# The end of a trunk-layer kernel: when the last expert adds the rows, loads its down weights and normalises the output

## The edit

Four things are changed, all in or after the last expert. (1) The running rows go into banks 0, 1, 2, 3, 6 and 7: two after each of the first two up quarters, one after the third, and one while the hidden product is awaited; the transposes and the down products use banks 4 and 5. (2) The down loads of groups 1 and 2 are split into two transfers each (tiles 3-4, 5-6 and 7-8, 9), each with a wait of its own. (3) Each scatter product waits only for its own half of the scaled rows, in the order 0, 2, 1, 3, 4, 5. (4) The last norm: VectorE takes statistics of each half as it is ready; tile 0 is normalised by ScalarE and then scaled and shifted by GpSimd; tiles 1 and 2 stay on VectorE, with the intermediate product kept in PSUM, and tile 2 is finished and stored in two halves.

```diff
+LAST_BANK = (0, 1, 2, 3, 6, 7)
+LAST_TURN = (4, 5, 4)
+LAST_ORDER = (0, 2, 1, 3, 4, 5)
+LAST_APART = ((1, 5), (2, 9))
...
-                    down(e, g)
-            for t in range(T):
-                sp.wait_ge(f_ready, t + 1)
-                dst = y_prompt[0] if t == 0 else y_sample[0, (t - 1) * P:t * P, :]
-                sp.dma_start(dst, x_r[:, t, :]).then_inc(stored, 16)
-            sp.wait_ge(stored, 16 * T)
+                    i0, i1 = DOWN_GROUPS[g]
+                    apart = [i for h, i in LAST_APART if last and h == g]
+                    down_rows(e, i0, *apart or (i1,), land_d[g])
+                    for i in apart:
+                        down_rows(e, i, i1, land_apart[LAST_APART.index((g, i))])
+
+            with sp.Fori(1, NE - 1) as e:
+                next_loads(e)
+            next_loads(NE - 1, last=True)
+            sp.wait_ge(f_ready, 1)
+            sp.dma_start(y_sample[0, 0:P, :], x_r[:, 1, :]).then_inc(stored, 16)
+            for w in range(2):
+                sp.wait_ge(f_last, w + 1)
+                cs = slice(w * BANK, (w + 1) * BANK)
+                sp.dma_start(y_sample[0, P:2 * P, cs], x_r[:, 2, cs]).then_inc(stored, 16)
+            sp.wait_ge(f_pool, 1)
+            sp.dma_start(y_prompt[0], x_r[:, 0, :]).then_inc(stored, 16)
+            sp.wait_ge(stored, 16 * (T + 1))
...
+            pool.wait_ge(ld_end, 32)
+            pool.wait_ge(f_norm, 1)
+            pool.tensor_tensor(x_r[:, 0, :], x_r[:, 0, :], l2g, ALU.mult).then_inc(f_norm, 1)
+            pool.wait_ge(f_norm, 2)
+            pool.tensor_tensor(x_r[:, 0, :], x_r[:, 0, :], l2b, ALU.add).then_inc(f_pool, 1)
...
-                    pe.matmul(banks[:, n, :], ident, x_r[:, t, dc * BANK:(dc + 1) * BANK],
+                    pe.matmul(banks[:, LAST_BANK[n], :], ident, x_r[:, t, dc * BANK:(dc + 1) * BANK],
...
+                    if last:
+                        pe.wait_ge(silu_done, e * 3 + 3)
+                        rows_so_far(((0, 1), (2, 4), (5,))[q])
...
-                pe.wait_ge(hid_done, e * 3 + (3 if last else 1))
-                if last:
-                    rows_so_far(range(3, 6))
-                else:
+                pe.wait_ge(hid_done, e * 3 + 1)
+                if not last:
                     pe.wait_ge(sel_ready, e * T + 2 * T)
                     gather((1, 0, 2)).then_inc(xe_done, 1)
                     pe.wait_ge(hid_done, e * 3 + 3)
                 for b, (i0, i1) in enumerate(FCH):
+                    if last and b == 0:
+                        rows_so_far((3,))
+                        pe.wait_ge(hid_done, e * 3 + 3)
+                    if last and b == 2:
+                        pe.wait_ge(hidt_cp, e * 3 + 1)
                     for i in range(i0, i1):
-                        x = pe.transpose(banks[:, b, (i - i0) * P:(i - i0 + 1) * P], hid_cols[:, i, :], ident)
+                        x = pe.transpose(banks[:, LAST_TURN[b] if last else b, (i - i0) * P:(i - i0 + 1) * P], hid_cols[:, i, :], ident)
...
-                    if last and g == 1:
-                        rows_so_far(range(3))
...
+                        if last and (g, i) in LAST_APART:
+                            pe.wait_ge(land_apart[LAST_APART.index((g, i))], 32)
...
-                    pe.wait_ge(y_cp, e * 2 + 2)
-                    for t in range(T):
-                        for dc in range(2):
-                            pe.matmul(banks[:, 2 * t + dc, :], selT[:, t * P:(t + 1) * P], yrow[:, dc * BANK:(dc + 1) * BANK],
-                                      start=False, stop=True, skip_group_check=True).then_inc(comb_done, 1)
+                    for n in LAST_ORDER:
+                        t, dc = divmod(n, 2)
+                        pe.wait_ge(y_cp, e * 2 + dc + 1)
+                        pe.matmul(banks[:, LAST_BANK[n], :], selT[:, t * P:(t + 1) * P], yrow[:, dc * BANK:(dc + 1) * BANK],
+                                  start=False, stop=True, skip_group_check=True).then_inc(comb_done, 1)
...
+                if t == 0:
+                    act.wait_ge(f_first, 1)
+                    act.activation(x_r[:, 0, :], banks[:, 0:2, :].rearrange("p w n -> p (w n)"), ACT.Identity, scale=s("rstd", 0, 1),
+                                   bias=s("nmr", 0, 1)).then_inc(f_norm, 1)
...
-                affine(x_r, t, l2g, l2b, sums).then_inc(f_ready, 1)
-
-            for t in range(T):
-                dve.wait_ge(comb_done, 6 * (NE - 1) + 2 * t + 2)
-                stats(t, sums).then_inc(f_var, 1)
-                if t == 0:
-                    final(0)
-            for t in range(1, T):
-                final(t)
+
+            def final_scale(t, cs):
+
+                b0 = LAST_BANK[2 * t]
+                z = banks[:, b0:b0 + 2, :].rearrange("p w n -> p (w n)")[:, cs]
+                link(dve.scalar_tensor_tensor(out=z, in0=z, scalar=s("mv", 2 * t, 2 * t + 1), in1=l2g[:, cs], op0=ALU.subtract, op1=ALU.mult))
+                return dve.scalar_tensor_tensor(out=x_r[:, t, cs], in0=z, scalar=s("rstd", t, t + 1), in1=l2b[:, cs],
+                                                op0=ALU.mult, op1=ALU.add)
+
+            final_half(0)
+            final_half(2)
+            final_half(1)
+            final_variance(0)
+            final_half(3)
+            final_rstd(0)
+            dve.tensor_scalar(s("nmr", 0, 1), s("mv", 0, 1), s("rstd", 0, 1), -1.0, ALU.mult, ALU.mult).then_inc(f_first, 1)
+            final_variance(1)
+            final_half(4)
+            final_half(5)
+            final_variance(2)
+            final_rstd(1)
+            final_scale(1, slice(0, D)).then_inc(f_ready, 1)
+            final_rstd(2)
+            for w in range(2):
+                final_scale(2, slice(w * BANK, (w + 1) * BANK)).then_inc(f_last, 1)
```

More of the change, by code:

```diff
@@ L450, in trunk_layer @@
         h2_first = sem("last_h2_first_half")
-        x_scaled = sem("x_scaled")
         mod2_cols = sem("second_mod_columns_ready")
@@ L470, in trunk_layer @@
         land_d = [sem(f"down_group{i}_loaded") for i in range(4)]
-        land_first = [sem(f"first_gate_row_group{k}_loaded") for k in range(2)]
+        land_apart = [sem(f"rows_apart{k}_loaded") for k in range(2)]
         first_used = sem("first_gate_half_quarters_used")
@@ L494, in trunk_layer @@
         f_std = sem("final_deviations")
-        f_ready = sem("final_rows")
+        f_first = sem("first_final_norm_ready")
+        f_norm = sem("first_final_rows_normalised_then_scaled")
+        f_pool = sem("first_final_rows")
+        f_ready = sem("second_final_rows")
+        f_last = sem("last_final_halves")
         stored = sem("outputs_stored")
@@ L592, in quarter, with down_rows @@
                 return reg(i * QUARTER, QUARTER).rearrange("p (k f) -> p k f", k=2)
+            def down_rows(e, i0, i1, land):
+                sp.dma_start(reg(DOWN0 + 2 * i0 * D, 2 * (i1 - i0) * D).rearrange("p (i d) -> p i d", d=D),
+                             w_down[0][e].rearrange("(p i) d -> p i d", p=P)[:, 2 * i0:2 * i1, :]).then_inc(land, 16)
             def down(e, g):
-                a, b = DOWN_GROUPS[g]
-                sp.dma_start(reg(DOWN0 + 2 * a * D, 2 * (b - a) * D).rearrange("p (i d) -> p i d", d=D),
-                             w_down[0][e].rearrange("(p i) d -> p i d", p=P)[:, 2 * a:2 * b, :]).then_inc(land_d[g], 16)
+                down_rows(e, *DOWN_GROUPS[g], land_d[g])
             def load_quarter(m, q):
@@ L603, in load_first @@
             def load_first(k):
[L604 to L608, removed]
+                sp.dma_start(first_columns[k], gate_up(0, 0, 0)[:, k, :]).then_inc(land_apart[k], 16)
             sp.wait_ge(job_done, J_PB[-1] + 1)
@@ L628, in _ @@
             sp.wait_ge(first_used, 3)
-            first_down(0, 1, 0)
+            down_rows(0, 0, 1, land_d[0])
             sp.wait_ge(first_used, 4)
-            first_down(1, 3, 0)
+            down_rows(0, 1, 3, land_d[0])
             sp.wait_ge(gate_used, 4)
-            first_down(3, 4, 1)
+            down_rows(0, 3, 4, land_d[1])
             sp.wait_ge(up_used, 1)
-            first_down(4, 7, 1)
+            down_rows(0, 4, 7, land_d[1])
             sp.wait_ge(up_used, 2)
@@ L638, in _, with next_loads @@
             down(0, 3)
-            with sp.Fori(1, NE) as e:
+            def next_loads(e, last=False):
                 for q, (used, n) in enumerate(((up_used, 1), (up_used, 0), (down_used, 3), (down_used, 2))):
@@ L1147, in expert @@
                         if first and q == 0:
-                            pe.wait_ge(land_first[kk], 16)
+                            pe.wait_ge(land_apart[kk], 16)
                         for b in range(len(FCH)):
@@ L1196, in expert @@
                 for g, (i0, i1) in enumerate(DOWN_GROUPS):
-                    if last and g == 1:
-                        rows_so_far(range(3))
                     pe.wait_ge(land_d[g], e * 16 + (32 if g < 2 else 16))
                     for i in range(i0, i1):
```

(29 more changed lines are left out.)

## The program it belongs to

```python
xe = jnp.take(xt, idx, axis=0)
hid = jax.nn.silu(jnp.einsum('ecd,edf->ecf', xe, w_gate)) * jnp.einsum('ecd,edf->ecf', xe, w_up)
ye = jnp.einsum('ecf,efd->ecd', hid, w_down) * gate[..., None]
out = jnp.zeros_like(xt).at[idx.reshape(-1)].add(ye.reshape(-1, D))
...
x = ln_affine(alpha * x + g2 * moe(h), ln2_g, ln2_b)
```

## The kernel as it stood

| what | us |
|---|---|
| time, median of 3 runs (lowest to highest) | 1848.45 (1847.93 to 1851.05) |
| the profiled execution's own time | 1849.77 |
| its span in the profile | 1847.9 |
| PE, DVE, ACT, POOL busy in the span | 1667.3, 509.1, 300.2, 43.6 |
| chain that ended last: share of DMA, PE, DVE | 52%, 42%, 3% |
| last up quarter: products of TensorE begin | 1795.67 |
| last down product ends, scaling of the rows begins | 1828.43, 1828.46 |
| last vector instruction begins, lasts | 1843.60, 1.28 |
| store of one output tile (512 KB), issue to landing | 2.6 |

### Profiler output for the unedited kernel

How to read it: one execution, slowest core, us unless ns; L and a number is a source line. 1 busy time by engine, 2 the same in 40 slices (tenths; PEclk the granted TensorE clock), 3 DMA queues, 4 the chain that set the end, 5 groups by cost and what they waited for, 6 DMA issues and landing times.

```text
span 1847.9 us, 18952 instructions
## 1 busy us (share of the span) xinstructions
PE 1667.3 (90%) x7808; PEld 783.1 (42%) x7808; DVE 509.1 (28%) x973; ACT 300.2 (16%) x636; POOL 43.6 (2%) x69
## 2 busy tenths in 40 slices
PE   5999999999989999888898988988898898988886
PEld 2767777778873333223322322322222232322322
DVE  5385647765770111011110101111010110101112
ACT  2443355464331000000000000000000000000000
POOL 2001000011000000000000000000000000000000
PEclk8999999999988999999999999999999999999999
DMA  9683343316559999999999999999999999999994
GB/s 357 224 275 101 114 126 91 92 50 219 204 201 399 424 429 432 430 430 431 433 427 429 431 430 431 430 431 429 430 430 430 431 430 431 430 430 430 431 432 207
DMA packets 60587, 639.50 MB, mean 346 GB/s; under 512 B 6253, under 2 KB 6429, under 8 KB 32381
## 3 DMA queue, kind: packets, MB, share of 16 engines
q1 hardware_dynamic: 57040, 629.96, 82.6%
q0 software_dynamic: 3504, 8.95, 1.5%
HBM read 635.18 MB, written 3.70 MB: 346 GB/s over the span
## 4 chain that ended last, share of the span: by engine, by line
DMA 52%; PE 42%; DVE 3%; ACT 1%; issue 1%; POOL 0%; SPq 0%; ACTq 0%; DVEq 0%
DMA ring<-in_w_exp_up 26%; DMA ring<-in_w_exp_gate 24%; PE banks L791 16%; PE banks L1136 13%; PE banks L1203 3%; PE banks L789 2%; PE banks L745 1%; PE banks L806 1%; DMA ring<-in_w_in 1%; PE banks L947 1%; PE banks L787 1%; PE banks L903 1%; PE banks L968 1%; PE banks L875 0%; PE banks L1125 0%
## 5 line engine op out<-in xcount | busy, mean ns | idle before, releaser
L1136 PE MATMUL banks<-ring,O 128*64 128x512 f32 x3048 | 655.7, 580 | 93.5 <-DMA ring<-in_w_exp_up 74.7
L1136 PEld LDWEIGHTS banks<-ring,O 128*64 128x64 f32 x3048 | 210.3, 135 | 542.1 <-issue 421.5
L1203 PE MATMUL banks<-ring,O 128*64 128x512 f32 x1408 | 321.7, 613 | 36.4 <-DMA ring<-in_w_exp_down 32.4
L1203 PEld LDWEIGHTS banks<-ring,O 128*64 128x64 f32 x1408 | 100.5, 141 | 246.5 <-issue 190.3
L791 PE MATMUL banks<-slot_parts,X_parts 128*128 128x512 f32 x672 | 183.3, 402 | 0.0
L1988 DVE TENSOR_TENSOR O<-O,banks 128x512 f32<-128x512 f32 (+1 forms) x48 | 30.8, 643 | 502.8 <-PE banks L1136 502.8
L1491 ACT ACTIVATE O<-banks 128x512 f32<-128x512 f32 (+1 forms) x48 | 23.5, 562 | 769.2 <-PE banks L1136 769.2
L791 PEld LDWEIGHTS banks<-slot_parts,X_parts 128*128 128x128 f32 x672 | 121.3, 188 | 39.5 <-issue 11.8
L1995 DVE TENSOR_TENSOR O<-banks,O 128x512 f32<-128x512 f32 x32 | 20.6, 686 | 344.0 <-PE banks L1203 344.0
L1973 DVE TENSOR_TENSOR X<-X,banks 128x512 f32<-128x512 f32 x90 | 61.9, 688 | 186.5 <-PE banks L1125 186.5
L1639 DVE TENSOR_TENSOR slot_parts<-ring,slot_parts 128x512 fp32r<-128x512 f32 x168 | 105.2, 685 | 15.3 <-ACT slot_parts L1252 14.6
(11 more groups left out here) (278 smaller groups left out, 1072.2 us busy)
## 6 DMA issues: line engine op xcount, KB each, us to landing
ring<-in_w_exp_up SPq DMA_DIRECT2D x63, 2816.0 KB, 33.8
ring<-in_w_exp_gate SPq DMA_DIRECT2D x63, 2816.0 KB, 32.1
ring<-in_w_exp_down SPq DMA_DIRECT2D x32, 3072.0 KB, 28.3
ring<-in_w_exp_down SPq DMA_DIRECT2D x15, 4096.0 KB, 31.6
ring<-in_w_in SPq DMA_DIRECT2D x16, 2048.0 KB, 9.8
ring<-in_w_exp_down SPq DMA_DIRECT2D x18, 1024.0 KB, 34.3
ring<-in_w_mod SPq DMA_DIRECT2D x16, 1024.0 KB, 9.9
O<-in_w_mod SPq DMA_DIRECT2D x8, 1024.0 KB, 5.1
```

The source lines that it names most:

```text
L1136: x = pe.matmul(banks[64 * w:64 * w + 64, 3 * m + b, 0:(i1 - i0) * P], xeT[:, 2 * (k % 4) + k // 4, :], w4[:, w, i0 * P:i1 * P], start=(k ...
L1203: x = pe.matmul(banks[64 * w:64 * w + 64, 6 + dc, :], hidT[:, i, 64 * w:64 * w + 64], wd[:, i, w, dc * BANK:(dc + 1) * BANK], start=(i == ...
```

## A guess before measuring

Bound by the weight stream until the last up quarter, then by one chain of products, copies and vector work. Down 5.0 us plus tail 3.4 us gained, in sum 8.4 us: 1840.0 us, range 1837.0 to 1843.5.

## Measured

Run time stayed within half a per cent, down by 0.32%.

The changed kernel took 1844.27 us, median of ten runs (1841.33 to 1846.74), against 1850.02 for the kernel before, also of ten (1847.93 to 1851.05). The ratio is 0.9968, with a 95% interval of 0.9960 to 0.9976: about 5.9 us faster (4.4 to 7.4). That is outside the forecast range, by 0.77 us at its upper end, and less than the 8.4 us that were forecast. The profiled execution has a span of 1844.9 us and a time of 1846.74, which is the slowest of the ten.

What follows compares the result with a forecast made beforehand.

Steps and rivals of the forecast that it cites:

- The rows delay the last up quarter by up to 0.3 us: Up stage: two rows cost about 1.9 us against about 1.5 us idle, so up to 0.3 us delay at the last quarter.
- The down products end near 1823.3: Down stage: split, the last product ends near 1823.3 instead of 1828.4; 0.3 to 0.5 us lost to loads, 5.0 us gained.
- One row is hidden behind the hidden product: After the last up quarter: two row blocks of 2.84 us each leave the chain, one row hidden; about 5.4 us left.
- The unsplit groups would make the earlier start wait: Down loads: with groups unsplit, the down products' earlier start would wait for loads; no size given for that wait.
- The end is 3.4 us shorter: Tail: last down product to last vector instruction 12.7 us instead of 16.4; extra store gives back about 0.3; 3.4 us gained.
- GpSimd's passes end before the vector work: Tail: GpSimd needs two passes of about 1.9 us, which end before the last vector instruction.
- The strongest way to no gain: Table reloads, passes stretched by several microseconds and a 2 us hold-up together give 1848 us; not faster: within 0.2% 0.06, slower 0.02.
- a reload of function tables: Last norm: the Identity on ScalarE reloads function tables between the square roots, 1.28 us a load.
- vector and GpSimd passes that stretch each other: Last norm: GpSimd's passes beside VectorE stretch both by several microseconds.
- the rows were to hold up the last up quarter by 2 us: Up stage, in the case of no gain: the moved rows hold up the last up quarter by 2 us.
- an end of the transfers near 1821.0: Down loads: transfers ended near 1821.0, read from 0.34 of the window 1820 to 1823; one tile takes 1.74 us of products.

## Looking back

### Why the prediction named the right gains and sized them too large

The kernel became faster, by 5.9 us (ratio 0.9968, interval 0.9960 to 0.9976), where 8.4 were forecast; the time was 1844.27 us and not 1840.0. The main cause of the gain is the one named: most products of the running rows leave the chain behind the last up quarter, the split loads let the down products use the time, and the new last norm shortens the end. The main cause of the shortfall is that the last down loads were usable later than forecast: TensorE waited 0.8 to 1.1 us for the load of down tiles 7 and 8, although the products ahead of it had also started 0.7 us later than forecast. With the end put back as before, the rest of the change took 3.6 us off the last expert's path in the profile (99.04 to 95.41 us from its first gate product to the end of the span; 0.9981 of the time before). With the rows put back where they were and the rest kept, 2.6 us went (99.04 to 96.47; the timed runs, 0.9993 with an interval of 0.9984 to 1.0002, do not tell this from nothing). Together, in a run that differs from the changed kernel only in that tile 0 is stored between the halves of tile 2, 6.2 us went (92.83). These are sums of one profiled execution each.

Step by step:

- The rows delay the last up quarter by up to 0.3 us. Right in three profiles: with the rows moved, the last up quarter began 47.02 to 47.14 us behind the first gate product of the last expert, against 46.81 before. In a fourth it was 47.50, behind a first gate quarter of 6.75 us instead of 5.18. In the profiled execution of the changed kernel it was 49.81, and the forecast had no such case. There TensorE had stood idle for 2.10 us, the granted clock was 0.50 at first, and the first up quarter took 6.78 us instead of 5.18. That quarter's load was late too: it began 27.98 us behind the gate product and not 26.8, for a reason that the trace does not show; no moved row had run yet. But the rows had taken up the idle time behind it, in which the kernel before catches up: there a gate quarter of 6.78 us at 1668.34 was followed by up quarters that again waited 1.01 and 1.52 us for their loads. The loads gained time meanwhile, so the down products ran without a wait and the net cost was about 1.6 us (49.81 + 27.77 against 47.05 + 28.91 in the run with tile 0 stored earlier). That execution was the slowest of ten. The three slowest (1846.2 to 1846.7 us) have the lowest mean granted clock, 0.976 to 0.978, the other seven 0.979 to 0.981; whether a slow quarter of the last expert is what they share is not shown.
- The down products end near 1823.3, 27.6 us behind the last up quarter, with 0.3 to 0.5 us lost to the loads. This step failed: where the up stage was on time they ended 28.9 us behind it, 1.3 us later, and the way from the first gate product to there became 3.6 us shorter (79.60 to 75.96 us) where 5.0 were forecast. With the old end put back, they waited 0.94 us for the load of down tiles 7 and 8, tile 7 started 21.8 us behind the last up quarter, and the last four tiles took 7.1 us more. What the forecast had wrong is the load, as the trace below the list shows.
- One row is hidden behind the hidden product, so that the transposes start 2.84 us earlier. Only 2.1 us came: from the end of the last up product to the first down product it took 3.43 us (1805.52 to 1808.95) and not 2.7, against 5.5 before. The row that was to hide behind the hidden product runs until 1806.58, 0.46 us longer than VectorE's product, and the third block of transposes waits for the copy of the first, whose bank it takes. In the profiles with a wait for tiles 7 and 8 this costs nothing, as an earlier start would only have made that wait longer.
- The unsplit groups would make the earlier start wait. Right: with groups 1 and 2 in one load each the wait was 2.81 us and the down products ended 2.3 us later.
- The end is 3.4 us shorter. This was sized too large: measured 2.6. The vector work ended 13.0 us behind the last down product and not 12.7: the halves of tile 2 take 0.75 us a pass where a whole pass takes 1.29, so four halves cost 0.4 us more than two whole passes. Behind it the end of the span came after 3.8 us and not 3.3. Two things bind there at once: the store of 512 KB of tile 0, issued at 1841.49 behind both halves of tile 2, and GpSimd. Its last instruction ended at 1839.81, but its drain (the instruction that closes its program) lasted until 1844.7. With tile 0 stored earlier SyncE was done 0.9 us ahead of the drain, and the end did not move (16.87 us from the scaling against 16.80). No run had the new end without GpSimd, so what the drain alone costs is not shown. The forecast said that GpSimd's passes end before the vector work; they did, by 1.3 us, and the engine still held the end.
- The strongest way to no gain, a reload of function tables and vector and GpSimd passes that stretch each other: the first did not come (ScalarE has one table load in the stretch, at 1808.91). The second came in small part at most: GpSimd's passes took 2.34 us instead of the 1.9 taken from a pass with a broadcast operand, and VectorE's whole passes beside them 1.28 to 1.29 as before. Third, the rows were to hold up the last up quarter by 2 us: it began 3.0 us late in the changed kernel's profile, with the slow quarter, and 0.2 to 0.8 us in the five others with moved rows.
- The base: the forecast subtracted from 1848.45 us, the median of three runs. Over ten runs the kernel before took 1850.02. Of the 4.27 us between forecast and result 1.57 are this. Taken from 1850.02, the same gain and range would have reached up to 1845.1 us, and the result would have lain inside: that the time fell just outside is as much chance in the base as error in the steps, and it does not make the steps right.

On the load: the forecast read the mean DMA share of 0.34 over 1820 to 1823 as an end of the transfers near 1821.0. By single microseconds (busy us of PE, PEld, DVE, ACT, POOL, then clock, DMA share, GB/s) that window of the kernel before is

```profile
1820.00:1821.00 1.00, 1.00 (x8) 0.34 (x6) 0.00 (x0) 0.00 (x0) 0.00 (x0) 1.00 0.72 303
1821.00:1822.00 1.00, 1.00 (x8) 0.38 (x6) 0.00 (x0) 0.00 (x0) 0.00 (x0) 1.00 0.28 115
1822.00:1823.00 1.00, 1.00 (x6) 0.29 (x4) 0.00 (x0) 0.00 (x0) 0.00 (x0) 1.00 0.02 8
```

So the transfers thin out until past 1822 and have no common end at 1821.0. Counted back from 1821.0 at 430 GB/s, the two tiles behind the pair (2.1 MB, 4.9 us) would put the pair at 1816.1, and 7.1 us of products at 1823.2, which is the forecast; it names no such count, so this is a reading of it. In the run with tile 0 stored earlier, where TensorE waited 0.91 us for the pair, the transfer engines were still busy for 0.38 of the 7.11 us behind the start of tile 7 (2.7 us, 1.13 MB at the window's mean of 159 GB/s), while the two tiles loaded behind that pair hold 2.1 MB: about half of them had moved before TensorE could start on the pair ahead of them. So a load in this stream was usable later than its share of the bytes says. Whether that is because the 16 engines do not end together or because the landing is noticed late, no run separates.

The sum: of the 8.4 us forecast, the way to the last down product gave 1.4 less and the end 0.8 less, which leaves the 6.2 us of the profile with tile 0 stored earlier, where the up stage was on time; that lies within the interval of the timed runs (4.4 to 7.4 us).

### What to carry to other kernels

When work is taken off a chain that runs beside a stream of loads, find for each consumer when its load was seen as landed, from an instruction that waited for it, and not when the transfer engines fall idle. Finer loads paid here only where the work ahead of them had moved (nothing alone, 2.3 us on top of the moved rows). An engine brought in for the last few microseconds can cost more than its instructions: read from a trace how long its closing instruction takes before counting on it. Idle time ahead of a loaded quarter is also the room in which a slow quarter is made up, and filling it gives that room away: the changed kernel's profile began its last up quarter 3.0 us late.

### What the runs showed of the hardware

- GpSimd's drain at the end of the program was recorded as 7.28 to 7.29 us in all six kernels in which it worked in the last norm, from the start of its last instruction of 2.34 us: 4.9 us behind the end of that instruction. That the instruction itself was over is seen from a store that waits for it: with tile 0 stored earlier it was issued at 1837.37 us, 0.2 us behind the recorded end, and the drain went on until 1842.1. SyncE's drain took 0.007 us, and those of ScalarE, VectorE and TensorE ended within 0.1 us of the end of their last instruction. In the kernel before, GpSimd's drain began at 600.7 us and took 19.2 us, and nothing waited for it.
- After about 2.1 us of idle time TensorE's granted clock fell in some cases and not in others. In the changed kernel the quarter at 785.34 us followed 2.08 us of idle time, had a granted clock of 0.50 (1.2 GHz) for its first 3.2 us and took 6.77 us; the one at 946.17 followed 2.10 us, had 1.00 (2.4 GHz) and took 5.18.
- GpSimd took 2.34 us for 1024 float32 elements a partition from two full operands, and 1.90 us where one operand was a broadcast. VectorE was busy for 2.2 to 2.3 us of each of the former and for 1.9 of the 5.6 us of the three latter, so how much of the difference is the operand is not shown. The Trainium skill ("GPSIMD Engine Reference", section 3.1) gives 2.6 cycles an element for a two-input operation and, in section 1, a clock of 1.2 GHz; that is an estimate of 2.2 us, and the pass of two full operands lies 0.1 us above it; the one with the broadcast lies 0.3 us below.
